# Sparse attention's last projection block: weight rounding, modulation products and their sum at other places in the programs

### What is the reference?

```python
mod = c_act @ ada_w[i] + ada_b[i]                  # 9 x 1024 values per layer
...
q, k, v, iq, ik, iw = jnp.split(x @ w_in, DSA_SPLITS, axis=-1)
q = rms(q.reshape(B, S, N_KV_HEADS, GROUP, HEAD_DIM)) * q_norm
...
_, sel = lax.top_k(score, k_top)                   # 64 keys per query
logits = jnp.einsum('bqhgd,bqkhd->bqhgk', qb, k_sel).astype(jnp.float32) * (HEAD_DIM ** -0.5)
p = jax.nn.softmax(logits, axis=-1).astype(v.dtype)
o = jnp.einsum('bqhgk,bqkhd->bqhgd', p, v_sel)
...
return o @ w_out
```

### Which lines change?

Four things move; no arithmetic is added or dropped. On ScalarE both halves of output block 5 are rounded before the copy of the second token half of Q1 (before: after the exponentials of pairs 0 and 1). On VectorE the first half's `gu_lo` follows the selection of keys (`top_keys(1)`; before: in the loop, at j = 2). The eight modulation products were one per pair, at j = 0 to 7; now five stand at j = 2 to 6, two ahead of the copy of the last heads and one behind it. On TensorE the sum of that vector moves from ahead of the output projection to between its first two blocks, and on ScalarE its copy changes places with the rounding of block 6's second half.

```diff
--- before.py
+++ after.py
@@ -747,7 +747,7 @@
                 if ks[-1] == KD - 1:
                     mm.then_inc(g_ready[half if g is None else g], 1)
 
-            def mixer_out(q, n0, par0=0, split_x=None, between=None, split_k=None):
+            def mixer_out(q, n0, par0=0, split_x=None, between=None, split_k=None, between_blocks=None):
 
                 for half in range(TT):
                     if half and between is not None:
@@ -758,6 +758,8 @@
                         if half:
                             pe.wait_ge(h_ready, 4 * q + d + 1)
                         if half == 0 and d:
+                            if between_blocks is not None:
+                                between_blocks()
                             for k in range(2):
                                 pe.wait_ge(split[k], n0 + 2)
                         gate_up(n0 + d, (par0 + d) % 2, half, g=d, split_k=split_k if half == 0 and d == 0 else None)
@@ -870,6 +872,10 @@
                 down_last(f, 1)
 
             def dsa(q):
+                def late_vector():
+                    pe.wait_ge(oT_out, PAIRS)
+                    ada_total(ADA_DSA + 1, TB[0])
+
                 def project(i, half):
 
                     n = DSA_BLOCK0 + i
@@ -984,9 +990,7 @@
                         turn_probs(j - 2)
                     if j >= 3:
                         attend(j - 3)
-                pe.wait_ge(oT_out, PAIRS - 1)
-                ada_total(ADA_DSA + 1, TB[0])
-                mixer_out(q, DSA_OUT0, split_k=oT_ready)
+                mixer_out(q, DSA_OUT0, split_k=oT_ready, between_blocks=late_vector)
 
             def rwkv(q):
                 turn_tile(q, 1)
@@ -1503,6 +1507,8 @@
                 for g in range(3, 7):
                     group(g)
                 root(3, 32, 48)
+                for i in range(2):
+                    round_out(0, i)
                 projected(Q1, 1)
                 for g in range(7, 9):
                     group(g)
@@ -1512,14 +1518,12 @@
                         turned_probs(j - 2)
                     if j < PAIRS:
                         exponents(j)
-                    if j < 2:
-                        round_out(0, j)
                     if j == PAIRS:
                         round_heads(0)
                         round_out(1, 0)
                 round_heads(1)
+                round_out(1, 1)
                 copy_mods(ADA_DSA + 1, ADA_DSA + 1, TB[0])
-                round_out(1, 1)
                 root_table()
                 deviation(q + 1, 0)
                 turned_tile(q + 1, 0)
@@ -2527,6 +2531,7 @@
                 dve.wait_ge(squared, 4)
                 mean_squares(q_sq[0], q_stats[0], q_stat[0])
                 top_keys(1)
+                rest_in(5, halves=range(0, 1))
                 dve.wait_ge(squared, 6)
                 mean_squares(q_sq[1], q_stats[1], q_stat[1])
                 inverse_root(3, q_stat[0])
@@ -2541,13 +2546,16 @@
                         inverse_root(4, q_stat[1])
                     if j >= 4:
                         heads_out(j - 4)
-                    if j in (2, 4):
-                        rest_in(5, halves=range(j // 2 - 1, j // 2))
-                    if j < PAIRS:
-                        ada_products(ADA_DSA + 1, range(j, j + 1))
+                    if j == 4:
+                        rest_in(5, halves=range(1, 2))
+                    if 2 <= j < PAIRS - 1:
+                        ada_products(ADA_DSA + 1, range(j - 2, j - 1))
                 rest_of_heads(0)
-                for j in range(PAIRS - 3, PAIRS):
+                for j in range(PAIRS - 3, PAIRS - 1):
                     heads_out(j)
+                ada_products(ADA_DSA + 1, range(PAIRS - 3, KD - 1))
+                heads_out(PAIRS - 1)
+                ada_products(ADA_DSA + 1, range(KD - 1, KD))
                 rest_of_heads(1)
                 rest_in(6)
                 out_and_norm(q, DSA_OUT0, mods_done=ADA_DSA + 2)
```

### Where does the old version spend its time?

How to read it: one execution, slowest core, us unless ns; L and a number is a source line. 1 busy time by engine, 2 the same in 40 slices (tenths; PEclk the granted TensorE clock), 3 DMA queues, 4 the chain that set the end, 5 groups by cost and what they waited for, 6 DMA issues and landing times.

```text
span 1259.1 us, 20232 instructions
## 1 busy us (share of the span) xinstructions
PE 1143.4 (91%) x7950; PEld 914.9 (73%) x7950; DVE 933.9 (74%) x1242; ACT 555.9 (44%) x797; POOL 9.7 (1%) x27
## 2 busy tenths in 40 slices
PE   5899999898689999999999997888978877999998
PEld 1678888776467788877788885666758865888886
DVE  4888888688967988878888886887880876644453
ACT  2454444455844444355445435493232213543331
POOL 2000000000000000000000000000000000000000
PEclk8999999899799999999999998889976788999999
DMA  9889887373229789866888893125321112655540
GB/s 328 285 286 321 304 292 263 134 267 69 67 68 347 273 294 321 309 227 232 288 299 299 291 348 115 50 85 168 124 67 38 51 54 99 201 170 199 200 167 34
DMA packets 185852, 252.88 MB, mean 201 GB/s; under 512 B 30449, under 2 KB 121585, under 8 KB 185777
## 3 DMA queue, kind: packets, MB, share of 16 engines
q1 hardware_dynamic: 181554, 251.32, 59.0%
q10 hardware_dynamic: 4224, 0.52, 0.3%
HBM read 249.71 MB, written 2.10 MB: 200 GB/s over the span
## 4 chain that ended last, share of the span: by engine, by line
PE 69%; DVE 17%; DMA 5%; issue 4%; ACT 4%; SPq 0%; POOL 0%; DVEq 0%; ACTq 0%; POOLq 0%
PE bank L725 20%; PE bank L727 19%; PE bank L726 19%; DVE ada_acc L1839 4%; DVE gu_lo L1911 3%; DMA last_raw<-in_ffn_w_down_dram 2%; DVE dn_lo L1921 1%; DMA front<-in_ada_w_dram 1%; ACT gu_hi L1334 1%; PE bank L1200 1%; PE bank L787 1%; PE bank L1085 1%; DMA ada_raw<-in_ada_w_dram 1%; PE bank L734 1%; DVE probs L2453 1%
## 5 line engine op out<-in xcount | busy, mean ns | idle before, releaser
L725 PE MATMUL bank<-gu_hi,xT_hi 128*128 128x512 f32 (+1 forms) x944 | 375.4, 398 | 22.4 <-DVE gu_lo L1911 9.1
L726 PE MATMUL bank<-gu_lo,xT_hi 128*128 128x512 f32 (+1 forms) x944 | 371.9, 394 | 0.0
L727 PE MATMUL bank<-gu_hi,xT_lo 128*128 128x512 f32 (+1 forms) x944 | 371.7, 394 | 0.0
L1911 DVE TENSOR_TENSOR gu_lo<-raw,gu_hi 128x2048 fp32r<-128x2048 f32 (+1 forms) x108 | 239.8, 2252 | 15.3 <-ACT gu_hi L1334 14.9
L725 PEld LDWEIGHTS bank<-gu_hi,xT_hi 128*128 128x128 f32 x944 | 180.9, 192 | 66.5 <-issue 17.5
L726 PEld LDWEIGHTS bank<-gu_lo,xT_hi 128*128 128x128 f32 x944 | 180.8, 192 | 38.7 <-issue 0.7
L727 PEld LDWEIGHTS bank<-gu_hi,xT_lo 128*128 128x128 f32 x944 | 180.7, 191 | 38.0
L1334 ACT CAST gu_hi<-raw 128x2048 fp32r<-128x2048 f32 (+1 forms) x108 | 200.2, 1883 | 13.8 <-DMA raw<-in_ffn_w_gu_dram 10.0
L1839 DVE SCALAR_TENSOR_TENSOR ada_acc<-ada_raw,cact,ada_acc 128x512 f32<-128x512 f32 x224 | 168.4, 752 | 11.1 <-DMA ada_raw<-in_ada_w_dram 1.2
L725 PE MATMUL bank<-dn_hi,hT_hi 128*128 128x512 f32 x320 | 132.6, 414 | 1.8 <-DVE dn_lo L1921 1.8
L1921 DVE TENSOR_TENSOR dn_lo<-raw,dn_hi 128x2048 fp32r<-128x2048 f32 x40 | 91.6, 2290 | 53.0 <-ACT dn_hi L1345 53.0
(11 more groups left out here) (285 smaller groups left out, 1176.0 us busy)
## 6 DMA issues: line engine op xcount, KB each, us to landing
raw<-in_ffn_w_gu_dram SPq DMA_DIRECT2D x176, 512.0 KB, 8.4
ada_raw<-in_ada_w_dram SPq DMA_DIRECT2D x128, 512.0 KB, 7.1
raw<-in_ffn_w_down_dram SPq DMA_DIRECT2D x40, 1024.0 KB, 5.0
raw<-in_rwkv_w_rkv_dram SPq DMA_DIRECT2D x24, 512.0 KB, 5.0
raw<-in_dsa_w_in_dram SPq DMA_DIRECT2D x16, 512.0 KB, 4.5
front<-in_ada_w_dram SPq DMA_DIRECT2D x8, 512.0 KB, 7.8
last_raw<-in_ffn_w_down_dram SPq DMA_DIRECT2D x4, 1024.0 KB, 8.2
raw<-in_dsa_w_out_dram SPq DMA_DIRECT2D x8, 512.0 KB, 4.9
```

The source lines that it names most:

```text
L725: nc.tensor.matmul(out_ap, sta_hi, mov_hi, start=start, stop=False, skip_group_check=True)
L726: nc.tensor.matmul(out_ap, sta_hi, mov_lo, start=False, stop=False, skip_group_check=True)
L727: return nc.tensor.matmul(out_ap, sta_lo, mov_hi, start=False, stop=stop, skip_group_check=True)
L1911: nc.vector.tensor_tensor(gu_lo[:, par, ks, 0:width], buf[:, i, 0:4 * width].rearrange("p (k c) -> p k c", k=4), gu_hi[:, par, ks, 0:width ...
```

### What were the times without the change?

| what | us |
|---|---|
| median of three runs (lowest, highest) | 1254.25 (1253.86, 1259.63) |
| the profiled execution's own time | 1260.84 |
| its span in the profile | 1259.1 |
| busy: TensorE, VectorE, ScalarE | 1143.4, 933.9, 555.9 |
| 308 to 324, first pairs: TensorE, VectorE, ScalarE busy | 8.69, 15.12, 14.59 of 16 |
| 324 to 341, later pairs: TensorE, VectorE, ScalarE busy | 12.32, 16.31, 12.03 of 17 |
| 341 to 350, last heads: TensorE, VectorE, ScalarE busy | 6.48, 5.92, 7.54 of 9 |
| 350 to 367, output projection: TensorE, VectorE, ScalarE busy | 16.19, 10.86, 5.14 of 17 |
| granted TensorE clock in these four stretches | 0.79, 0.80, 1.00, 1.00 |

### What happened to the run time?

Change in run time: -0.32%.

Over 12 runs of each kernel the median went from 1256.46 us to 1252.03 us. The ratio is 0.9968 with a 95% interval of 0.9953 to 0.9984, so the kernel became about 4.0 us faster (2.0 to 5.9, from the interval and 1256.46). The profiled execution took 1250.44 us, its span is 1248.7 us.

What follows compares the result with a forecast made beforehand. VectorE was taken to bound the kernel through the pairs. 2.2 (subtraction) + 0.7 (product) - 0.2 (copy slipping) = 2.7 us, so 1254.25 - 2.7 = 1251.5 us, 8 times in 10 between 1247.5 and 1255.5.

Steps and rivals of the forecast that it cites:

- The subtraction: VectorE, loop of pairs: the 2.28 us subtraction fits whole into the 2.96 us pause ahead of the last squares; saves 2.2 us.
- The casts on ScalarE: ScalarE, ahead of the copy of Q1's second half: two casts need 3.76 us, idle is 3.55; copy slips about 0.2 us.
- The product at the second pair: VectorE, second pair: this modulation product lay on the path, so taking it out of the loop saves 0.7 us.
- The products of the first and the last pair: VectorE, first and last pair: removing these products of about 0.7 us saves nothing, as VectorE waited for exponentials there anyway.
- the three at their new places: VectorE, last copy of heads: two products fit into the 1.62 us ahead of it, the third into 1.12 us behind.
- The sum: TensorE, output projection: first block starts about 1 us earlier, sum fits into the second block's wait; counted as nothing.
- The rival: TensorE, first output block: lower clock costs 5.5 us more, time about 1257 us; no chance of its own given.

### Why was the prediction right, and where two terms of it were not?

The forecast was 1251.5 us, 2.7 us under 1254.25, in a range from 1247.5 to 1255.5; measured were 1252.03 us, in the range and on the side that was forecast. The main cause of the gain is that VectorE's 2.2 us subtraction for the output weights left its loop over pairs of heads and went into a pause of VectorE ahead of it. Below, the stretch is the time from the start of the first sum of query squares to the start of the last residual of sparse attention, both on VectorE; it took 78.29 us before and 75.50 after.

- The subtraction was put at 2.2 us. With ScalarE's casts alone moved, the stretch took 78.13 us; with the subtraction moved too, 75.90: 2.23 us. Put back alone into the changed kernel, it cost 1.90 us. One such subtraction takes 2.28 us in the trace. The Trainium skill, "VectorE: DVE Perf Modes", section "The perf-mode tier table", gives 2293 ns for a two-tensor operation of 2048 fp32 elements in SBUF; this trace agrees.
- The casts on ScalarE were charged with 0.2 us, because two of 1.88 us were to go into a pause of 3.55 us. This term had the wrong sign. The copy behind them kept its place (11.38 us behind the first squares before, 11.37 after): in the trace an instruction can start before the one ahead of it has ended, so the two casts, 3.72 us together, start at 302.87 us and the copy behind them at 306.54, 3.67 us later. Moved alone, the casts gained 0.16 to 0.19 us (78.13 against 78.29 and 78.32 us), as the shares of the second pair then start 0.08 us after the last step of the maxima (316.43 and 316.51 us in that kernel), without a wait for exponentials; before, it was 0.24 us (317.52 and 317.76).
- The product at the second pair was put at 0.7 us. Together with the sum's move it brought 0.73 us (78.13 to 77.40) with the casts moved and the subtraction still in the loop, and nothing with the casts in the loop too (78.30 us against 78.29), for then the exponentials, behind ScalarE's casts, ended last. So the saving needed the casts out of the way: through the first pairs of the kernel before (308 to 324 us) ScalarE was busy for 14.59 of 16 us, hardly less than VectorE with 15.12. In the changed kernel the products and the sum brought only 75.90 - 75.50 = 0.40 us, as part was given back by TensorE. Chain of waits after the change (start us, us, what):

```profile
317.60 1.54 PE bank L944 x6
319.14 1.05 PE bank L956 x4
320.19 0.43 PE bank L959 x4
320.62 1.63 PE bank L932 x8
322.25 0.02 issue
322.27 0.29 DVE probs L2457
```

The maxima of the fifth pair start at 322.27 us, 0.14 us after the product ahead of them had ended and 0.23 us later than without a wait, and the chain goes through TensorE's logits. TensorE works through these 4.6 us without a pause at a granted clock of 0.50, the lower level (1.2 GHz); at the upper level the same eight products for logits take 0.93 us instead of 1.65. With the sum alone put back, the same loop ran in an execution in which the upper level came sooner: these logits took 0.93 us, VectorE did not wait, and the shares of the last pair started 44.51 us after the first squares instead of 44.76. The 0.25 us between the two are thus the clock of one execution, and not a cost of the new order; how often it falls so, the timed runs do not tell.
- The products of the first and the last pair were said to save nothing, and the three at their new places to cost nothing. Both held: behind the exponentials VectorE waits 0.62 and 0.84 us where they stood, and the late ones lie in the pauses around the last copy of heads. The reason given for the first pair was not quite what the trace before shows: the shares did not wait there, for the exponentials ended at 313.81 us and the shares started at 313.84, so the product just filled the time.
- The sum was counted as nothing, since TensorE's second output block waits for VectorE anyway. In the whole change it waits 0.50 us even behind the sum. But the move is not idle: put back alone, with the products late, the part behind the last shares took 32.67 us instead of 30.74, and the whole stretch 77.18 us, 1.68 us more.
- The rival, a lower clock through the first output block, did not come: TensorE went from the last heads straight into it, and the sum behind it ran in 1.02 us at a granted clock of 1.00. With the sum put back, the sum and the block's start did fall into the lower level (0.50 from 345.25 to 347.29 us).

Taken one after the other, the steps are 0.16 (casts) + 2.23 (subtraction) + 0.40 (products with the sum) = 2.79 us, the whole difference between 78.29 us before and 75.50 after; as successive differences they must add up, and in another order the subtraction counts 1.90. The forecast had 2.2 + 0.7 - 0.2 = 2.7. That the sums agree to 0.1 us is partly luck: the casts came out 0.36 us better than forecast, the products 0.3 us worse. So is the agreement in the total, for the 1254.25 us it started from lie 2.2 us under the median of twelve runs, 1256.46. The shift stays through the two FFNs that follow: they took 206.64 and 201.82 us before, 206.52 and 201.66 after. The timed runs show 4.0 us (2.0 to 5.9), which holds 2.8. What lies above 2.8 is not put down to the change: the RWKV layer, untouched, took 259.93 and 253.60 us in two executions of the same unchanged kernel, and that kernel timed against itself came out 2 us off.

### What carries over to other kernels?

Here work left a busy engine's loop with profit where it landed in a pause of that engine, and as far as the next engine in the loop did not end last: with ScalarE's casts still in the loop, moving the products gave nothing (78.30 us against 78.29), and with the casts out of it 0.73 us. A late producer needs its consumer moved with it: with the sum left at its old place, TensorE waited 1.48 us for the late products, and what follows the loop took 1.93 us longer, part of it at the lower clock level. Where executions differ by more than the change is worth, measure between two landmarks around the change: the stretch here repeated to 0.03 us in two traces of one kernel, while the runs of the kernel before went from 1253.86 to 1261.95 us.

### What did the runs show of the hardware?

TensorE showed the lower clock level in stretches in which it was busy throughout. After the change the stretch 317.60 to 322.20 us has 4.60 us of busy time at a granted clock of 0.50; ahead of it TensorE had idled for 0.76 us and, some 3 us earlier, for 2.14 us. In the execution with the sum put back, with the same order of work up to there, TensorE was busy without a pause from 313.48 us on, at 0.50 up to 317.50 and at 1.00 from 317.88 to 319.61: the lower level lay one step earlier in the loop, and VectorE did not wait for it. In the RWKV layer of the kernel before, 24.87 of 27.0 us (940 to 967) were busy at 0.50; in its second execution the matching 23.5 us had 20.82 busy at 0.58, and after the change 23.3 us had 21.72 busy at 0.58. In that stretch executions of the same unchanged kernel part by 2.9 us: VectorE's wait that ends there was 25.22 us in one and 22.32 in the other.

The Trainium skill, "TensorE: Matmul & The Clock Gate", section "What's actually happening", knows two states, 1.2 and 2.4 GHz, of which the lower is the default. The runs agree with two levels: the sum of the modulation vector took 2.05 us at a granted clock of 0.50, behind a wait of 1.48 us, and 1.02 us at 1.00, behind a block of products without a pause.
